# Who makes the low weight parts of the first block's output projections: VectorE in place of GpSimd

## The chip, the cores and the metric

The kernel runs on one core of one Trainium2 chip. The metric is the device time of one execution in microseconds (us). PE is TensorE, DVE is VectorE, ACT is ScalarE, POOL is GpSimd and SP is the engine that issues most DMAs.

## The reference, cut to what matters

Two blocks run over 256 rows of 1024 features, in fp32. Only the end of the first block's token mixer is touched by the change:

```python
def token_mixer(h, p, attend):
    z = h @ p['w_in'] + p['b_in']
    ...
    y_hy = hyena(z[..., COL_HY:COL_Q], p) @ p['w_hy_out']        # 512 x 1024
    y_na = attend(q, k, v).reshape(B, L, D_NA) @ p['w_na_out']   # 512 x 1024
    gate = jax.nn.sigmoid(z[..., COL_G_HY:N_PROJ])
    merged = gate[..., :D_MODEL] * y_hy + gate[..., D_MODEL:] * y_na
    return merged @ p['w_out']                                   # 1024 x 1024

x_next = x + g1 * token_mixer(h, p, attend_latent)
x_next = x_next + g2 * peer(modulate(x_next, norm2_g, sh2, sc2), p)
```

`g1`, `g2`, `sh2` and `sc2` come from `silu(c) @ w_ada`. A second block (attention, a state space layer and a gated FFN, two layers of them) follows.

## The kernel before

**Split products.** fp32 weights and activations are split in a high part (`w_hi`, `a_hi`, a rounded copy) and a low part (`w_lo`, `a_lo`, what is left), and a product is three matmuls: hi by hi, lo by hi, hi by lo (line 807, `product`). A weight chunk is 128 x 1024 values. Its way is: SP loads it to a ring `wring` of 6 places, ACT copies it to `w_hi` (line 1272), then POOL (two halves, lines 2535 and 2537) or DVE (one instruction, line 1636) subtracts to make `w_lo`. `w_hi` and `w_lo` have 4 places each. Before the change DVE makes the low parts of `w2_up` and `w2_dn` alone, both in the second block, and POOL all others.

**The order of chunks.** One list (`weight_order`) sets the order for SP, ACT, POOL, DVE and PE. Around the change it is, with hy, na and wo for the chunks of `w_hy_out`, `w_na_out` and `w_out`, and d24 to d31 for the last eight chunks of `w_adaT`:

hy0 hy1 d24 hy2 hy3 d25 na0 na1 d26 na2 na3 d27 wo0 d28 wo1 d29 wo2 d30 wo3 d31 wo4 wo5 wo6 wo7, then the 16 chunks of `w_pq` (pq0 and on).

The d chunks are not split. DVE alone uses each, in a "dot" (line 1990, a multiply and a sum over 1024 values, in place in `wring`). SP works strictly through the list. Before it loads chunk number c it waits until chunk c - 6 has left the ring, that is until its low part is made (line 768 is the load) or, for a d chunk, until its dot is done. So SP loads d26 only after dot 24, na2 behind d26; d27 only after dot 25, wo0 behind d27; wo1 only after dot 26, wo2 behind it; d31 only after dot 28.

**The order on each engine.** The low parts are put into an engine's program by a `SplitStream`: at each wait of that engine for a step of PE (`due`), all low parts are inserted whose places in the two rings are free by that step. The engine then executes in its program's order, and where the high part of a chunk isn't there it stands. On DVE the work of this stretch is: the reads of the gate banks (line 1979), dots 21 to 23, the reads of mix 0 and 1 (line 2037), dot 24, mix 2 and 3, dot 25, mix 4 and 5 (lines 2039 and 2041, which add to `merged`), dot 26, mix 6 and 7, dot 27, eight low parts `a_lo` of the turned `merged` (line 1704), dots 28 to 31, and the four reads of wout (line 2056, 2059). On PE it is: 24 matmuls for mix 0 and 1 with hy0 and hy1, and likewise mix 2 and 3 (hy2, hy3), mix 4 and 5 (na0, na1), mix 6 and 7 (na2, na3); then transposes of `merged` (mT, line 862), wout 0 and 1 in four steps of 12 matmuls (wo0 to wo3, with the second half of the transposes between wo1 and wo2), wout 2 and 3 (wo4 to wo7). The high parts on ACT stand in one go before the copy `a_hi` of mT 0 (up to wo2), so ACT doesn't wait for DVE there.

Of the kernel before, what the change touches and what calls it, by code (L numbers as in the profile page):

```python
# [401 lines left out]
def build(nc, d, where, out):  # L402
# [7 lines left out]
    wplan = weight_order(turn)  # L410
# [88 lines left out]
    lo_ready_v = S("weights_lo_ready_vector")  # L499
    low_turn, low_counts = {}, {"pool": 0, "vector": 0}  # L500
    for n_, c_ in enumerate(split_chunks):
        who = "vector" if wplan[c_][0] in ("w2_up", "w2_dn") else "pool"
        low_counts[who] += 1
        low_turn[n_] = (who, low_counts[who])

# [2098 lines left out]
```

How the kernel before makes its waits and increments, by code:

```python
    def settle(self):  # L398
        self.eng.wait_ge(*self.last)
# [146 lines left out]
    def wait_filled(eng, name, i):  # L546
        due(eng, name, i)
        eng.wait_ge(psum_filled, turn[(name, i)] + 1)
# [4 lines left out]
    def wait_read(eng, name, i):  # L553
        due(eng, name, i)
        eng.wait_ge(*read_value(name, i))
# [189 lines left out]
    def finish(sp):  # L745
        for t in range(TT):
            sp.wait_ge(S("out_ready"), t + 1)
            sp.dma_start(out[:, t, :], x[:, t, :]).then_inc(S("out_stored"), 16)
        sp.wait_ge(S("out_stored"), 16 * TT)
# [2 lines left out]
    @block.sync  # L752
    def _(sp):
        for c, (name, l, i, n, *_) in enumerate(wplan):
            if c == 4:
                sp.dma_start(consts[:], d["consts"]).then_inc(S("consts_in"), 16)
            if c == 4 * ADA_FIRST:
                sp.dma_start(x[:], d["x"].rearrange("p (a b) -> p a b", b=D)).then_inc(S("x_in"), 16)
            if second_block <= c < second_block + RING:
                sp.wait_ge(S("pair_used"), wring_freed(c % RING))
                sp.wait_ge(S("pair_dot"), PICKS - 1)
            if c >= RING:
                if c - RING in split_turn:
                    sp.wait_ge(*low_done(split_turn[c - RING]))
                else:
                    sp.wait_ge(*used(c - RING))
            src = d[name][i] if l is None else d[name][l, i]
            sp.dma_start(wring[:, c % RING, 0:n], src).then_inc(weights_in[c % RING], 16)
        finish(sp)
# [2 lines left out]
    @block.tensor  # L772
# [115 lines left out]
        pe.wait_ge(S("c_ready"), 1)
        for i in range(3):
```

## Time and profile before

| | us |
|---|---|
| median of three runs | 2325.16 (2323.0 to 2326.46) |
| time of the profiled execution | 2326.6 |
| its span | 2324.7 |
| busy: PE, DVE, ACT, POOL | 2033.3, 1359.5, 1002.6, 1050.1 |

The span is the time between the first and the last instruction of the profiled execution; 1.9 us of its time lie outside it. The stretch that the change touches lies between 325 and 412 us of the span. Of a matmul the profile shows a modelled end, so PE's pace is read from the distance of starts.

### The profile page before, as it was taken

The page shows a single profiled execution, that of the slowest core. Times are in us where ns is not written, and L with a number is a line of the kernel's source. Part 1 is how long each engine was busy: PE and PEld are TensorE (multiplying, and loading weights), DVE is VectorE, ACT ScalarE, POOL GpSimd, SP SyncE. Part 2 cuts the span into 40 slices and gives each one's busy share as a digit, 9 for nine tenths or more (in the row PEclk, how much of TensorE's full clock was granted, in tenths as well). Part 3 has the DMA queues.
Part 4 walks back from the last instruction along what each step waited for, and adds up shares of the span by engine and source line. Part 5 has one row for each costly group of instructions (what it writes and reads, how often), then busy time and mean ns, then how long its engine had stood idle before and what let it go on. Part 6 is the DMA issues. An engine that isn't in the chain of part 4 may idle for free.

```text
span 2324.7 us, 27013 instructions
## 1 busy us (share of the span) xinstructions
PE 2033.3 (87%) x9644; PEld 1490.2 (64%) x9644; DVE 1359.5 (58%) x2720; ACT 1002.6 (43%) x1806; POOL 1050.1 (45%) x844
## 2 busy tenths in 40 slices
PE   7898988877777878787899898999999998988998
PEld 1676666843333333333698677789988976778997
DVE  3676664476666676665256545167753673425776
ACT  2431443431221212121445677355564466745555
POOL 1362446754444444442587538710037854773000
PEclk9898998999989998899999999999999999999999
DMA  9232556399999999999554344445544533445553
GB/s 342 65 122 68 202 188 209 98 408 421 421 421 421 421 421 421 421 421 418 170 172 147 127 134 156 145 163 182 190 158 164 185 100 127 156 152 165 189 190 109
DMA packets 111446, 534.39 MB, mean 230 GB/s; under 512 B 12496, under 2 KB 12880, under 8 KB 77904
## 3 DMA queue, kind: packets, MB, share of 16 engines
q1 hardware_dynamic: 67104, 244.72, 31.5%
q0 software_dynamic: 38720, 275.96, 28.8%
q10 hardware_dynamic: 5488, 11.98, 1.5%
q8 instruction: 77, 1.26, 0.2%
q14 instruction: 57, 0.47, 0.1%
HBM read 531.49 MB, written 1.11 MB: 229 GB/s over the span
## 4 chain that ended last, share of the span: by engine, by line
PE 54%; DMA 25%; ACT 7%; DVE 6%; POOL 4%; issue 4%; ACTq 0%; SPq 0%; DVEq 0%; POOLq 0%
PE psum L807 52%; DMA pair_rows<-in_peer_uv,arena 10%; DMA arena<-in_peer_uv,arena 6%; DMA wring<-in_peer_uv,arena 5%; ACT w_hi L1272 2%; POOL w_lo L2537 2%; POOL w_lo L2535 2%; PE psum L862 1%; ACT arena L1283 1%; ACT arena L1575 1%; DMA dve_junk<-acs_rows 1%; DVE arena L1711 1%; ACT arena L1520 1%; DMA wring<-in_w_in_hy 1%; DMA wring<-in_w_out 1%
## 5 line engine op out<-in xcount | busy, mean ns | idle before, releaser
L2535 POOL TENSOR_TENSOR w_lo<-wring,w_hi 128x512 fp32r<-128x512 f32 x282 | 384.0, 1362 | 627.1 <-ACT w_hi L1272 585.4
L1272 ACT ACTIVATE w_hi<-wring 128x1024 fp32r<-128x1024 f32 (+1 forms) x414 | 431.0, 1052 | 312.5 <-PE psum L807 270.3
L807 PE MATMUL psum<-w_hi,a_hi 128*128 128x512 f32 (+1 forms) x1056 | 426.8, 404 | 56.0 <-POOL w_lo L2537 43.3
L807 PE MATMUL psum<-arena 128*128 128x512 f32 (+7 forms) x1142 | 349.2, 465 | 81.5 <-ACT arena L1464 41.8
L807 PE MATMUL psum<-w_lo,a_hi 128*128 128x512 f32 (+1 forms) x1056 | 415.6, 394 | 0.0
L807 PE MATMUL psum<-w_hi,a_lo 128*128 128x512 f32 (+1 forms) x1056 | 415.2, 393 | 0.0
L2537 POOL TENSOR_TENSOR w_lo<-wring,w_hi 128x512 fp32r<-128x512 f32 x282 | 391.8, 1389 | 0.0
L807 PE MATMUL psum<-a_hi,w_hi 128*128 128x256 f32 x1312 | 375.4, 286 | 8.7 <-POOL w_lo L2537 4.1
L807 PE MATMUL psum<-a_lo,w_hi 128*128 128x256 f32 x1312 | 373.4, 285 | 0.0
L807 PE MATMUL psum<-a_hi,w_lo 128*128 128x256 f32 x1312 | 373.2, 284 | 0.0
L807 PEld LDWEIGHTS psum<-arena 128*128 128x128 f32 (+2 forms) x1142 | 189.4, 204 | 227.0 <-issue 165.4
L807 PE MATMUL psum<-pair_rows,arena 128*128 128x512 f32 x512 | 257.0, 655 | 64.2 <-ACT arena L1464 64.2
L807 PEld LDWEIGHTS psum<-w_hi,a_hi 128*128 128x128 f32 x1056 | 203.9, 193 | 110.9 <-POOL w_lo L2537 31.0
L807 PEld LDWEIGHTS psum<-a_hi,w_hi 128*128 128x128 f32 x1312 | 254.3, 194 | 11.7 <-POOL w_lo L2537 4.5
L807 PEld LDWEIGHTS psum<-a_lo,w_hi 128*128 128x128 f32 x1312 | 254.4, 194 | 0.7
L807 PEld LDWEIGHTS psum<-a_hi,w_lo 128*128 128x128 f32 x1312 | 254.0, 194 | 0.0
L807 PEld LDWEIGHTS psum<-pair_rows,arena 128*128 128x128 f32 x512 | 104.8, 210 | 213.6 <-issue 125.0
L807 PEld LDWEIGHTS psum<-w_lo,a_hi 128*128 128x128 f32 x1056 | 204.0, 193 | 42.3 <-issue 2.9
L807 PEld LDWEIGHTS psum<-w_hi,a_lo 128*128 128x128 f32 x1056 | 203.1, 192 | 42.8
L2576 POOL DMA_INDIRECT pair_rows<-in_peer_uv,arena x128 | 140.6, 1099 | 173.8 <-PE psum L807 169.6
L1636 DVE TENSOR_TENSOR w_lo<-wring,w_hi 128x1024 fp32r<-128x1024 f32 x132 | 161.6, 1224 | 60.3 <-ACT w_hi L1272 56.7
L1459 ACT ACTIVATE arena<-arena 128x4 f32<-128x4 f32 (+1 forms) x66 | 13.6, 206 | 338.5 <-DVE arena L2171 338.5
(251 smaller groups left out, 2379.1 us busy)
## 6 DMA issues: line engine op xcount, KB each, us to landing
wring<-in_w_up SPq DMA_DIRECT2D x88, 512.0 KB, 3.4
wring<-in_w_xbc SPq DMA_DIRECT2D x48, 512.0 KB, 3.3
wring<-in_w_dn SPq DMA_DIRECT2D x44, 512.0 KB, 3.3
wring<-in_w_adaT SPq DMA_DIRECT2D x32, 512.0 KB, 4.2
wring<-in_w_qkv SPq DMA_DIRECT2D x32, 512.0 KB, 3.5
wring<-in_w_z SPq DMA_DIRECT2D x32, 512.0 KB, 3.3
wring<-in_w_g SPq DMA_DIRECT2D x32, 512.0 KB, 3.4
wring<-in_w_ps SPq DMA_DIRECT2D x32, 512.0 KB, 3.3
```

The lines of the kernel that those rows point to most:

```text
L807: mm = lambda o, a, b, start, stop: nc.tensor.matmul(o, a, b, start=start, stop=stop, skip_group_check=True)
L862: m = nc.tensor.transpose(o[0:s.shape[-1], j * n:(j + 1) * n], s, ident[0:n, 0:n])
L1272: a.reaches(A(w_hi[:, n % SPLIT_RING, 0:width], wring[:, c % RING, 0:width], ACT.Copy), hi_ready, n + 1)
L1283: a.reaches(A(out_, in_, func, **kw), *read_value(name, i))
L1459: a.reaches(A(pact[:, cols_q], pdot[:, cols_q], ACT.Gelu), S("gelu_ready"), q + 1)
L1520: a.done(A(pr[:, h, 0:n_keys], pr[:, h, 0:n_keys], ACT.Exp, bias=amax2[:, h:h + 1], accum_out=asum2[:, h:h + 1]))
L1575: a.done(A(Lm[:, i % 2, (4 * half + j) * P:(4 * half + j + 1) * P], rows[:, j * P:(j + 1) * P], ACT.Relu, bias=acs_s[:, h:h + 1], scale=-1.0))
L1636: v.reaches(T.tensor_tensor(w_lo[:, r, 0:width], wring[:, c % RING, 0:width], w_hi[:, r, 0:width].bitcast(F32), ALU.subtract), *low_done(n))
L1711: v.done(T.tensor_tensor(o, a_, b_, op))
L2535: nc.gpsimd.tensor_tensor(w_lo[:, r, 0:half], wring[:, c % RING, 0:half], w_hi[:, r, 0:half].bitcast(F32), ALU.subtract)
L2537: nc.gpsimd.tensor_tensor(w_lo[:, r, half:width], wring[:, c % RING, half:width], w_hi[:, r, half:width].bitcast(F32), ALU.subtract).then_ ...
L2576: pool.indirect_dma_start(out=pair(n), out_offset=None, in_=d["peer_uv"], in_offset=bass.IndirectOffsetOnAxis(ap=pidx[:, g, j:j + 1], axis ...
```

## The change

```diff
--- before.py
+++ after.py
@@ -499,7 +499,7 @@
     lo_ready_v = S("weights_lo_ready_vector")
     low_turn, low_counts = {}, {"pool": 0, "vector": 0}
     for n_, c_ in enumerate(split_chunks):
-        who = "vector" if wplan[c_][0] in ("w2_up", "w2_dn") else "pool"
+        who = "vector" if wplan[c_][0] in ("w_hy_out", "w_na_out", "w_out", "w2_up", "w2_dn") else "pool"
         low_counts[who] += 1
         low_turn[n_] = (who, low_counts[who])
 
```

The low parts of 16 chunks (hy0 to hy3, na0 to na3, wo0 to wo7) go from POOL to DVE. Where they stand in DVE's program follows from the rule of `SplitStream`. Nothing else is changed; PE, ACT and SP have the same programs, but for the semaphore that says that a low part is there.

On DVE, in the stretch of mix 0 to 3. The rows at line 1636 are low parts; line 1711 and 2027 close the columns of `w_adaT`, line 2037 reads mix 0 and 1 and then mix 2 and 3, line 1990 is a dot with the read of its sum, line 2039 and 2041 read mix 4:

```order
 L1711 TENSOR_TENSOR small_values<-small_values,cols 128x24
 L2027 SCALAR_TENSOR_TENSOR small_values<-small_values,cols 128x8
+L1636 TENSOR_TENSOR w_lo<-wring,w_hi 128x1024 x3
 L2037 TENSOR_TENSOR arena<-psum,arena 128x512 x2
 L1990 ISA wring,small_values<-wring,dve_junk 128x1024
 L1990 ISA small_values 128x1
+L1636 TENSOR_TENSOR w_lo<-wring,w_hi 128x1024 x2
 L2037 TENSOR_TENSOR arena<-psum,arena 128x512 x2
 L1990 ISA wring,small_values<-wring,dve_junk 128x1024
 L1990 ISA small_values 128x1
+L1636 TENSOR_TENSOR w_lo<-wring,w_hi 128x1024 x2
 L2039 TENSOR_TENSOR arena<-psum,arena 128x512
```

The low parts of hy2, hy3 and na0 now stand ahead of the read of mix 0; those of na1 and na2 between dot 24 and the read of mix 2; those of na3 and wo0 between dot 25 and the read of mix 4. Ahead of these, the low parts of hy0 and hy1 stand before the read of gate 6. Behind them, that of wo1 stands between dot 26 and mix 6, and that of wo2 between dot 27 and the first `a_lo`.

On DVE, at the end of the dots: line 1990 is dot 31, lines 2056 and 2059 read wout 0 and 1 into x:

```order
 L1990 ISA wring,small_values<-wring,dve_junk 128x1024
 L1990 ISA small_values 128x1
+L1636 TENSOR_TENSOR w_lo<-wring,w_hi 128x1024 x4
 L2056 TENSOR_TENSOR dve_junk<-psum,arena 128x512
 L2059 TENSOR_TENSOR x_rows<-x_rows,dve_junk 128x512
 L2056 TENSOR_TENSOR dve_junk<-psum,arena 128x512
 L2059 TENSOR_TENSOR x_rows<-x_rows,dve_junk 128x512
+L1636 TENSOR_TENSOR w_lo<-wring,w_hi 128x1024
```

The low parts of wo3 to wo6 now stand behind dot 31 and ahead of the read of wout 0, that of wo7 ahead of the read of wout 2.

## Rows read from the trace of the kernel before

**Rows 1.** page, whole execution: line engine op out<-in xcount | busy, mean ns | idle before

```profile
L2535 POOL TENSOR_TENSOR w_lo<-wring,w_hi 128x512 fp32r<-128x512 f32 x282 | 384.0, 1362 | 627.1 <-ACT w_hi L1272 585.4
...
L1636 DVE TENSOR_TENSOR w_lo<-wring,w_hi 128x1024 fp32r<-128x1024 f32 x132 | 161.6, 1224 | 60.3 <-ACT w_hi L1272 56.7
```

**Rows 2.** timeline of PE, 348 to 397 us: start, took, what, idle before

```profile
348.12 0.77 PE L807 MATMUL psum<-w_hi,a_hi 128*128 128x512 f32 x1 [3.92 <-POOL w_lo L2537]
...
353.30 0.39 PE L807 MATMUL psum<-w_hi,a_hi 128*128 128x512 f32 x1
353.53 0.39 PE L807 MATMUL psum<-w_lo,a_hi 128*128 128x512 f32 x1
...
374.85 0.77 PE L807 MATMUL psum<-w_hi,a_hi 128*128 128x512 f32 x1 [5.09 <-DVE a_lo L1704]
...
391.30 0.77 PE L807 MATMUL psum<-w_hi,a_hi 128*128 128x512 f32 x1 [3.47 <-POOL w_lo L2537]
...
397.12 0.47 PE L807 MATMUL psum<-w_hi,a_hi 128*128 128x512 f32 x1 [1.49 <-POOL w_lo L2537]
```

**Rows 3.** stretches: length, PE, PEld, DVE, ACT, POOL busy (x), PEclk, DMA share, GB/s

```profile
348.00:353.00 5.00, 4.88 (x12) 3.84 (x13) 0.00 (x0) 1.55 (x2) 5.00 (x5) 0.50 0.89 274
353.00:356.00 3.00, 3.00 (x14) 2.50 (x13) 0.69 (x1) 1.06 (x1) 3.00 (x3) 0.97 0.18 71
```

**Rows 4.** timeline of SP, the weight loads, 346 to 387 us

```profile
346.89 0.33 SPq L768 DMA_DIRECT2D wring<-in_w_adaT  x1
...
359.44 1.42 SPq L768 DMA_DIRECT2D wring<-in_w_out  x1
...
364.47 0.33 SPq L768 DMA_DIRECT2D wring<-in_w_out  x1
...
365.32 0.43 SPq L768 DMA_DIRECT2D wring<-in_w_out  x1
...
386.56 0.33 SPq L768 DMA_DIRECT2D wring<-in_w_adaT  x1
```

**Rows 5.** timeline of ACT, the high parts, 343 to 372 us

```profile
343.38 1.04 ACT L1272 ACTIVATE w_hi<-wring 128x1024 fp32r<-128x1024 f32 x1
344.78 1.06 ACT L1272 ACTIVATE w_hi<-wring 128x1024 fp32r<-128x1024 f32 x1 [0.35 <-DMA wring<-in_w_hy_out]
347.43 1.06 ACT L1272 ACTIVATE w_hi<-wring 128x1024 fp32r<-128x1024 f32 x1 [1.60 <-DMA wring<-in_w_na_out]
...
365.44 1.06 ACT L1272 ACTIVATE w_hi<-wring 128x1024 fp32r<-128x1024 f32 x1 [8.07 <-DMA wring<-in_w_out]
368.21 1.06 ACT L1272 ACTIVATE w_hi<-wring 128x1024 fp32r<-128x1024 f32 x1 [1.71 <-DMA wring<-in_w_out]
371.77 1.06 ACT L1272 ACTIVATE w_hi<-wring 128x1024 fp32r<-128x1024 f32 x1 [2.50 <-DMA wring<-in_w_out]
```

**Rows 6.** timeline of DVE, 338 to 392 us

```profile
337.99 0.43 DVE L1704 TENSOR_TENSOR a_lo<-psum,a_hi 64x256 fp32r<-64x256 f32 x1 [3.91 <-ACT a_hi L1279]
...
343.51 1.42 DVE L2037 TENSOR_TENSOR arena<-psum,arena 128x512 f32<-128x512 f32 x2 [1.12 <-ACT arena L1424]
344.85 2.01 DVE L1990 CUSTOM_DVE_ANT_0 wring<-wring,dve_junk 128x1024 f32<-128x1024 f32 x1
...
356.86 2.18 DVE L1990 CUSTOM_DVE_ANT_0 wring<-wring,dve_junk 128x1024 f32<-128x1024 f32 x1
...
360.33 0.69 DVE L2039 TENSOR_TENSOR arena<-psum,arena 128x512 f32<-128x512 f32 x1 [1.29 <-PE psum L807]
...
363.22 1.22 DVE L1990 CUSTOM_DVE_ANT_0 wring<-wring,dve_junk 128x1024 f32<-128x1024 f32 x1
...
373.33 1.42 DVE L1704 TENSOR_TENSOR a_lo<-psum,a_hi 128x256 fp32r<-128x256 f32 x4 [2.25 <-ACT a_hi L1279]
...
391.68 1.22 DVE L1990 CUSTOM_DVE_ANT_0 wring<-wring,dve_junk 128x1024 f32<-128x1024 f32 x1 [2.86 <-DMA wring<-in_w_adaT]
```

**Rows 7.** chain that ended last, 315 to 480 us: start, took, what

```profile
433.75 12.66 PE psum L807 x104
```

## Prediction, made before the run

> **What bounds the kernel now.** I read the page first, then the timeline of PE in the touched stretch, then those of SP, ACT and DVE there. On the page a low part costs POOL two instructions of 1362 and 1389 ns, and DVE one of 1224 ns [rows 1]: the reader is to see that DVE does the same work in less than half the time. In the stretch from 325 to 412 us, PE waits three times for POOL's low parts, 8.9 us in all: 3.92 us ahead of mix 2, 3.47 ahead of wo3, 1.49 ahead of wout 2 and 3. The fourth long wait, 5.09 us ahead of wout 0, is for `a_lo` [rows 2]. Behind the stretch nothing can take up a delay: the chain that ended last goes on through PE's matmuls for pq [rows 7]. So a shift of wout 3's end is a shift of the whole.
>
> A second reading decides the case. SP's loads are released one by one: d26 is issued at 346.89, just as dot 24 (344.85 + 2.01 = 346.86) ends; d31 at 386.56 [rows 4, 6]. A round trip of a chunk is from its issue to the start of its high part. I read three: wo0 359.44 to 365.44, 6.0; wo1 364.47 to 368.21, 3.74; wo2 365.32 to 371.77, 6.45 [rows 4, 5]. That of d31 is 386.56 to 391.68, 5.1 [rows 4, 6]. Before, only POOL and PE stood behind these trips, and POOL issues no load of the ring. After, DVE stands behind them, with the dots that release the next load further down its own program.
>
> **The change part by part.** A low part costs DVE 1.22 us, with 0.08 from the high part's end to its start.
>
> hy0 and hy1: nothing. DVE is idle 3.91 us ahead of 337.99 [rows 6], and 2 x 1.22 = 2.4 us fit in with the gate reads behind them. Without that cover they would cost 2.4 us.
>
> Mix 0 and 1. High parts end at 344.42 (hy2), 345.84 (hy3) and 348.49 (na0) [rows 5]. Low parts: 344.5 to 345.7, 345.9 to 347.15, 348.57 to 349.8. PE gets hy2 at 345.85 rather than 348.12, a gain of 2.3 us for the moment, and fills mix 3 by about 351.3. But the reads of mix 0 and 1, which began at 343.51 and take 1.42 [rows 6], begin at 349.8 and end at 351.2, and dot 24 ends at 352.4 (its undisturbed duration is 1.22, that at 363.22 [rows 6]), where it ended at 346.86. **5.5 us late.**
>
> Trip of na2. SP issues d26 at 352.45 and na2 at 352.8. DVE makes the low part of na1 (to 353.7) and stands before that of na2. Its trip is not in the rows alike; the nearest is that of wo0, second behind a d chunk too, 6.0 with a third chunk beside it. I take 5.9: high part 358.7 to 359.8, low part to 361.1. Bounds: 3.74 and 6.45. The reads of mix 2 and 3 end at 362.5, dot 25 at 363.7. Before it ended at 356.86 + 2.18 = 359.04 [rows 6]: **4.7 us late**.
>
> Trip of wo0. SP issues d27 at 363.75, wo0 at 364.1. High part 370.0 to 371.1 by the 6.0 of before; DVE makes na3 meanwhile and ends wo0's low part at 372.4. Only then come the reads and sums of mix 4 and 5: from 360.33 to 363.22 they took 2.9 [rows 6], I take 2.8. They end at 375.2, dot 26 at 376.4, where it ended at 363.22 + 1.22 = 364.4: **12.0 us late**. PE's work for mix 4 to 7 (filled by 369) is not on this path any more.
>
> Trip of wo1. Issued at 376.45, high part 380.2 to 381.3 (3.74), low part to 382.6. Mix 6 and 7: 2.8, to 385.4. Dot 27 to 386.6. The high part of wo2, issued at 377.3, ends at 384.8 (6.45 + 1.06), so the low part is made 386.65 to 387.9, and the first four `a_lo`, 1.42 us [rows 6], end at 389.3. PE starts wout 0 at 389.4 instead of 374.85: **14.5 us late**.
>
> wo0 to wo2 on PE, the second four `a_lo`, dots 28 to 30 and the issue of d31 keep their distances. Dot 31 begins at 391.68 + 14.5 = 406.2 and ends at 407.4, and only behind it comes wo3's low part, to 408.7. PE starts wo3 at 408.8, before at 391.30: **17.5 us late**; POOL had made it beside the dots.
>
> End. wo3's 12 matmuls took from 391.30 to 397.12 - 1.49 = 395.63, 4.33 us; all at the lower clock of 1.2 GHz they take 12 x 0.42 = 5.1: between 348 and 353 us, at a granted clock of 0.50, 12 of them fill 5 us [rows 3]. I take 4.7, to 413.5. wo4, wo5 and wo6 are there at 410.0, 411.2 and 412.4, so the wait of 1.49 is gone, and wout 2 begins at 413.5 against 397.12: **16.4 us late**. wo7 stands behind the reads of wout 0 and 1 and its high part; by 419 it is made, and PE needs it three quarters on, at 421.7: nothing, and what it is late beyond 2.7 us would be paid in full.
>
> POOL: 32 instructions fewer. Its low parts of pq have four chunks of lead; no gain. What SP loads later (pq0 from 391 to some 409) is not needed before 430: nothing; this cover is some 15 us.
>
> **Sum:** 2326.6 of the profiled execution + 16.4 = 2343.0. The median stands 1.4 below that execution: 2325.2 + 16.4 = **2341.6**. Bounds: the trips of na2 and wo0 at 3.74 instead of 5.9 and 6.0 take away 2.2 each, d31's at 3.74 another 1.4: +10.6. At 6.45 they add 1, wo1's at 5.9 adds 2.2, the lower clock through 0.4: +20. So 2335.8 to 2345.2 for this case alone.
>
> **A rule against the trace.** DVE's dot takes 2.01 and 2.18 us where POOL makes low parts, and 1.22 where it doesn't [rows 6]. The Trainium skill, page "SBUF — State Buffer", section "Who interferes with whom", states that a DVE instruction with two SBUF inputs contends with a GpSimd instruction that reads SBUF, and that the loser waits for the whole instruction; by that rule, the trace agrees. The two dots alone would be 0.79 + 0.96 = 1.8 us shorter, 2323.4 if it were all that changed, and it is part of the first rival.
>
> **Rivals.**
> A, faster. The waits of PE for low parts shrink because DVE is quicker, and the two disturb each other no more. mix 2 starts 2.3 us earlier; if the wait of 1.65 left there lets the clock stay, 12 matmuls gain 12 x (0.42 - 0.23) = 2.3, by the distance of the starts at 353.30 and 353.53 [rows 2]; the 1.49 at wout 2 goes; the dots give 1.8. Together -7.9: 2317. For it speaks that every one of these waits names POOL [rows 2]; the wait of 1.49 us ahead of wout 2 left the matmuls behind it at full pace. It decides if na2 and wo0 land before DVE comes to them. Against it: na2 can't be issued before dot 24 ends, which is one low part (1.2 us) ahead of na2's on DVE, and no trip is under 3.7 [rows 4, 5]. Chance 7%.
> B, hardly slower. The delay stays at the 4.7 us of dot 25, as one trip alone is seen and DVE catches up with the full banks of mix 4 to 7 behind it: 2329.9, with +0 to +9 around it. For it speaks that the 5.5 us of dot 24 shrink to 4.7 at dot 25. It decides if wo0's trip is done when DVE comes to it, 2.7 us after dot 25 (two low parts and what lies between); against it, no trip is under 3.7. Chance 12%, of which 5 within 0.2%.
> C, slower still. A further trip: `a_lo` waits for wo2 behind a slower wo1, and PE's lower clock lasts into wout 2: +20 to +26, 2348. Chance 7%.
> That the order would be another than written is out: the program fixes it.
>
> **How the numbers follow.** The forecast has 74%, with 2341.6; A 7, B 12, C 7. 0.2% is 4.7 us, about what a measurement can tell. Slower by more: 74 + 7 + 7 of B = 88%. Within: 5%. Faster: 7%. The range leaves out A, most of B and the upper end of C: 2332 to 2347.5.
>
> **What would show it.** In the profile after: DVE at line 1636 waiting for ACT's `w_hi` three times, some 5 us each, ahead of mix 2, mix 4 and mix 6, and each time a load of SP issued just before; dot 24 ending near 352, dot 25 near 364, dot 26 near 376; PE starting wout 0 near 389 and wout 2 near 413; the stretch after 430 the same, shifted. Wrong if trips are much shorter than 5 us, if the starts of wout 2 shift by under 10 us, or if a later stretch gives time back.

## The result

The changed kernel takes 2336.5 us (median of six runs, 2332.5 to 2340.4) against 2324.4 for the one before (six runs, 2322.4 to 2332.9). The medians differ by 12.1 us. The ratio of the times, which I use for every comparison below, is 1.0043, with a 95% interval of 1.0025 to 1.006: +10.0 us, between +5.8 and +14.

To compare traces I use one **stretch**: from PE's start on mix 0 to ACT's first instruction at line 1316, which reads the first transposes of the new x. Its ends in the profile before are, as start, duration and instruction:

```profile
338.52 0.47 PE L807 MATMUL psum<-w_hi,a_hi 128*128 128x512 f32 x1 [1.05 <-issue]
...
415.01 3.76 ACT L1316 ACTIVATE a_hi<-psum,small_values 128x256 fp32r<-128x256 f32 x8 [2.10 <-PE psum L862]
```

That is 76.49 us. In the profile after, PE starts mix 0 at 336.39, and the end is:

```profile
422.88 3.76 ACT L1316 ACTIVATE a_hi<-psum,small_values 128x256 fp32r<-128x256 f32 x8 [0.82 <-PE psum L862]
```

86.49 us: **+10.0**. The two spans differ by 5.9 only: this profile of before had reached mix 0 2.1 us later, and it took 2.0 us more behind the stretch (1909.7 against 1907.7). Ahead of mix 0 the change moves only the low parts of hy0 and hy1, and in e3_wo and e6_dots_early_pool, which leave these on POOL as before, mix 0 is reached at 336.08 and 335.38. Behind the stretch the thirteen profiled executions of this document took between 1907.5 and 1917.7 us. So both are scatter between executions, as far as one execution of each kernel can tell.

Inside the stretch the scatter is smaller. Four kernels have the same programs up to the end of dot 24 (the change, e2_hy_na, e4_four_back and e11_wo1_back); it comes 13.95, 14.60, 13.67 and 14.30 us behind mix 0. Differences of the stretch under 1 us are therefore not read as effects.

### The profile page after: what moved, and what is told of

The parts are those of the page before. It is cut to its first block, busy times and chain, and to the rows that moved or that the text cites. A ratio compares the mean times of both kernels' runs of the same rounds, so it can differ in the third digit from the quotient of the medians.

```text
span 2330.6 us, 26998 instructions
## 1 busy us (share of the span) xinstructions
PE 2022.7 (87%) x9644; PEld 1484.8 (64%) x9644; DVE 1382.0 (59%) x2736; ACT 1003.1 (43%) x1806; POOL 1004.4 (43%) x812
## 4 chain that ended last, share of the span: by engine, by line
PE 54%; DMA 24%; ACT 7%; DVE 7%; issue 4%; POOL 4%; ACTq 0%; another core or an unknown queue 0%; SPq 0%; DVEq 0%; POOLq 0%
PE psum L807 52%; DMA pair_rows<-in_peer_uv,arena 10%; DMA arena<-in_peer_uv,arena 7%; DMA wring<-in_peer_uv,arena 4%; ACT w_hi L1272 2%; POOL w_lo L2537 2%; POOL w_lo L2535 2%; PE psum L862 2%; ACT arena L1283 1%; ACT arena L1575 1%; DMA dve_junk<-acs_rows 1%; DMA wring<-in_w_ada 1%; ACT arena L1520 1%; DVE arena L1711 1%; DVE arena L2455 1%
## 5 line engine op out<-in xcount | busy, mean ns | idle before, releaser
L2535 POOL TENSOR_TENSOR w_lo<-wring,w_hi 128x512 fp32r<-128x512 f32 x266 | 360.6, 1356 | 619.2 <-ACT w_hi L1272 574.4
L2537 POOL TENSOR_TENSOR w_lo<-wring,w_hi 128x512 fp32r<-128x512 f32 x266 | 369.9, 1391 | 0.0
L807 PE MATMUL psum<-pair_rows,arena 128*128 128x512 f32 x512 | 250.1, 641 | 71.1 <-ACT arena L1464 71.1
L1636 DVE TENSOR_TENSOR w_lo<-wring,w_hi 128x1024 fp32r<-128x1024 f32 x148 | 181.2, 1224 | 82.6 <-ACT w_hi L1272 78.9
```

What stands on the lines that cost most here:

```text
L807: mm = lambda o, a, b, start, stop: nc.tensor.matmul(o, a, b, start=start, stop=stop, skip_group_check=True)
L1636: v.reaches(T.tensor_tensor(w_lo[:, r, 0:width], wring[:, c % RING, 0:width], w_hi[:, r, 0:width].bitcast(F32), ALU.subtract), *low_done(n))
L2535: nc.gpsimd.tensor_tensor(w_lo[:, r, 0:half], wring[:, c % RING, 0:half], w_hi[:, r, 0:half].bitcast(F32), ALU.subtract)
L2537: nc.gpsimd.tensor_tensor(w_lo[:, r, half:width], wring[:, c % RING, half:width], w_hi[:, r, half:width].bitcast(F32), ALU.subtract).then_ ...
```

## The profile after

PE, from mix 0 to wout 0, each with its idle time in brackets; the rows answer to [rows 2]:

```profile
336.39 0.47 PE L807 MATMUL psum<-w_hi,a_hi 128*128 128x512 f32 x1 [1.05 <-issue]
...
343.77 0.47 PE L807 MATMUL psum<-w_hi,a_hi 128*128 128x512 f32 x1 [1.66 <-DVE w_lo L1636]
...
357.69 0.47 PE L807 MATMUL psum<-w_hi,a_hi 128*128 128x512 f32 x1 [2.78 <-DVE w_lo L1636]
...
383.11 0.77 PE L807 MATMUL psum<-w_hi,a_hi 128*128 128x512 f32 x1 [7.96 <-DVE a_lo L1704]
```

mix 2 starts 7.38 us behind mix 0, where it was 9.60. This is the gain of the faster low parts, 2.2 us, and the matmuls behind the wait of 1.66 us keep their pace. Then it is lost: wout 0 starts 46.72 us behind mix 0, where it was 36.33. The reason is on DVE. Its low parts and dots, which answer to [rows 6]:

```profile
349.13 1.21 DVE L1990 CUSTOM_DVE_ANT_0 wring<-wring,dve_junk 128x1024 f32<-128x1024 f32 x1
...
356.32 1.23 DVE L1636 TENSOR_TENSOR w_lo<-wring,w_hi 128x1024 fp32r<-128x1024 f32 x1 [4.83 <-ACT w_hi L1272]
...
358.66 1.22 DVE L1990 CUSTOM_DVE_ANT_0 wring<-wring,dve_junk 128x1024 f32<-128x1024 f32 x1
...
365.83 1.22 DVE L1636 TENSOR_TENSOR w_lo<-wring,w_hi 128x1024 fp32r<-128x1024 f32 x1 [4.81 <-ACT w_hi L1272]
...
369.62 1.22 DVE L1990 CUSTOM_DVE_ANT_0 wring<-wring,dve_junk 128x1024 f32<-128x1024 f32 x1
...
375.52 1.23 DVE L1636 TENSOR_TENSOR w_lo<-wring,w_hi 128x1024 fp32r<-128x1024 f32 x1 [4.67 <-ACT w_hi L1272]
...
398.75 1.23 DVE L1990 CUSTOM_DVE_ANT_0 wring<-wring,dve_junk 128x1024 f32<-128x1024 f32 x1 [2.63 <-DMA wring<-in_w_adaT]
...
400.02 1.22 DVE L1636 TENSOR_TENSOR w_lo<-wring,w_hi 128x1024 fp32r<-128x1024 f32 x1
```

Three times line 1636 waits 4.7 to 4.8 us for a high part: for na2, wo0 and wo1. Each time SP had issued the load only when the dot just ahead in DVE's own program had ended (rows that answer to [rows 4]):

```profile
350.38 0.33 SPq L768 DMA_DIRECT2D wring<-in_w_adaT  x1
350.76 0.91 SPq L768 DMA_DIRECT2D wring<-in_w_na_out  x2
359.91 0.33 SPq L768 DMA_DIRECT2D wring<-in_w_adaT  x1
360.29 0.43 SPq L768 DMA_DIRECT2D wring<-in_w_out  x1
...
370.88 0.33 SPq L768 DMA_DIRECT2D wring<-in_w_out  x1
371.25 0.43 SPq L768 DMA_DIRECT2D wring<-in_w_adaT  x1
371.73 0.43 SPq L768 DMA_DIRECT2D wring<-in_w_out  x1
...
393.85 0.33 SPq L768 DMA_DIRECT2D wring<-in_w_adaT  x1
```

Dot 24 begins at 349.13 and ends at 350.34; d26 is issued at 350.38, na2 at 350.76. Dot 25 ends at 359.88; d27 at 359.91, wo0 at 360.29. Dot 26 ends at 370.84; wo1 at 370.88. ACT's high parts, which answer to [rows 5], give the trips (from the issue of a load to the start of the high part):

```profile
355.23 1.06 ACT L1272 ACTIVATE w_hi<-wring 128x1024 fp32r<-128x1024 f32 x1 [7.36 <-DMA wring<-in_w_na_out]
...
364.74 1.06 ACT L1272 ACTIVATE w_hi<-wring 128x1024 fp32r<-128x1024 f32 x1 [7.21 <-DMA wring<-in_w_out]
374.43 1.06 ACT L1272 ACTIVATE w_hi<-wring 128x1024 fp32r<-128x1024 f32 x1 [8.63 <-DMA wring<-in_w_out]
377.04 1.06 ACT L1272 ACTIVATE w_hi<-wring 128x1024 fp32r<-128x1024 f32 x1 [1.55 <-DMA wring<-in_w_out]
```

na2 4.47 us (350.76 to 355.23), wo0 4.45 (360.29 to 364.74), wo1 3.55, wo2 5.31 (371.73 to 377.04); d31 4.9 (393.85 to 398.75). In all PE waits in the stretch for (total, times, longest):

```profile
PE psum L807 <- DVE w_lo L1636: 10.7, 3, 6.3
PE psum L807 <- DVE a_lo L1704: 9.0, 2, 8.0
PE psum L862 <- DVE arena L2041: 4.8, 1, 4.8
```

Together 24.5 us, against 14.7 for the waits of the same kind before (8.9 for POOL's low parts and 5.8 for `a_lo`): 9.8 us more.

PE around wo3 and the start of wout 2:

```profile
401.39 0.77 PE L807 MATMUL psum<-w_hi,a_hi 128*128 128x512 f32 x1 [6.26 <-DVE w_lo L1636]
...
406.22 0.51 PE L807 MATMUL psum<-w_hi,a_lo 128*128 128x512 f32 x1
406.58 0.40 PE L807 MATMUL psum<-w_hi,a_hi 128*128 128x512 f32 x1
```

wo3 starts 65.00 us behind mix 0 (before 52.78), wout 2 70.19 (before 58.60).

## The experiments

Each kernel is compared with the one before by the ratio of its time and by the stretch of its profile. Three explanations are set against each other. By the **trip theory**, the loss is DVE waiting for round trips of loads that its own dots release. By the **load theory**, it is the work of the low parts on DVE itself. By the **contention theory**, what counts is that POOL and DVE slow each other.

| kernel | stretch, us | against 76.49 | ratio of time (95%) |
|---|---|---|---|
| the change | 86.49 | +10.0 | 1.0043 (1.0025 to 1.006) |
| e1_hy | 74.89 | -1.6 | 1.0004 (0.999 to 1.0017) |
| e2_hy_na | 78.81 | +2.3 | 1.0017 (1.0004 to 1.003) |
| e3_wo | 85.99 | +9.5 | 1.0058 (1.0041 to 1.0075) |
| e4_four_back | 76.53 | 0.0 | 1.002 (1.0008 to 1.0031) |
| e5_dots_early | 68.50 | -8.0 | 0.9971 (0.9956 to 0.9986) |
| e6_dots_early_pool | 72.17 | -4.3 | 0.9969 (0.9957 to 0.9981) |
| e7_hy_dots_early | 68.95 | -7.5 | 0.9972 (0.9957 to 0.9986) |
| e8_ballast | 86.10 | +9.6 | 1.0039 (1.0024 to 1.0054) |
| e9_ballast_reduce | 76.59 | +0.1 | 1.0005 (0.9993 to 1.0017) |
| e10_mixed | 67.73 | -8.8 | 0.9952 (0.9936 to 0.9967) |
| e11_wo1_back | 85.92 | +9.4 | 1.0036 (1.0021 to 1.005) |

The stretch is of one execution each. It and the ratio agree within 5 us, with the largest gaps in e4_four_back (0.0 against +4.7) and e3_wo (+9.5 against +13.5).

**Parts of the change.** e1_hy, e2_hy_na, e3_wo and e4_four_back change nothing but the choice of the engine in the line of the change. Shortened (in the code the chunks are listed one by one, besides w2_up and w2_dn):

```diff
-who = "vector" if wplan[c_][0] in ("w2_up", "w2_dn") else "pool"
+who = "vector" for these and for:
+# e1: hy0 to hy3    e2: hy0 to hy3, na0 to na3    e3: wo0 to wo7
+# e4: all 16 but na2, wo0, wo1, wo3               e11: all 16 but wo1
```

> Only the low parts of hy0 to hy3 are made by VectorE; na and wo stay on GpSimd. I compare the stretch from PE's start on mix 0 to ACT's first instruction at line 1316: 76.5 us before, 86.5 after the whole change. Trip theory (VectorE stands behind the round trips of chunks whose load its own dots release): no such trip stands behind hy, hy2 is there 2.3 us earlier, so the stretch shrinks by 3 to 6 us and the time is 2319 to 2322. Load theory (each low part on VectorE costs by its work): a quarter of +10, so +2.5 us. Contention theory (what counts is that GpSimd and VectorE disturb each other): -1 to 0.

Measured: stretch -1.6, time within noise (2326.9 against 2325.7). The load theory's +2.5 did not come, nor the gain of 3 to 6 us that I expected by the trip theory; nearest was the contention theory with -1 to 0, so this run alone does not decide between these two. PE in e1_hy:

```profile
343.58 0.47 PE L807 MATMUL psum<-w_hi,a_hi 128*128 128x512 f32 x1 [1.66 <-DVE w_lo L1636]
...
350.33 0.47 PE L807 MATMUL psum<-w_hi,a_hi 128*128 128x512 f32 x1 [1.02 <-POOL w_lo L2537]
...
370.45 0.77 PE L807 MATMUL psum<-w_hi,a_hi 128*128 128x512 f32 x1 [4.87 <-DVE a_lo L1704]
```

mix 2 starts as early as after the whole change, but na0 at 350.33, and the two after it, wait for POOL again, and the wait ahead of wout 0 stays 4.87 us. Dot 26, which releases the load of wo2, ends only 1.2 us earlier than before (24.7 us behind mix 0 against 25.9), and wo2's high part stands on ACT ahead of what wout 0 needs. Faster low parts alone gain 1.6 us in this stretch, and nothing that the time shows.

> The low parts of hy and na are made by VectorE, those of wo by GpSimd. Trip theory: dot 24 comes 5.6 us late as after the whole change, na2's trip (4.5 us) is seen once, dot 25 is 3 us late, and no trip of wo stands in the way: the stretch is 2 to 3 us longer than before (78.5 to 79.5). Load theory: half of +10, so +5 us.

Measured: stretch +2.3, time +0.17%. As the trip theory had it (78.5 to 79.5), and under the load theory's +5; the choice for na, with na2's trip in it, costs 3.9 us over e1_hy.

> Only the low parts of wo0 to wo7 are made by VectorE. Trip theory: the trips of wo0 and wo1 are both paid, and dot 31's place ahead of wo3 too: the stretch is 7 to 8.6 us longer than before. Load theory: half of +10, so +5 us. Its sum with the run in which only hy moves, about +10 or less, tells that na adds little by itself.

Measured: stretch +9.5, time +0.58%, above both expectations. The low parts of wo alone cost about as much as all 16: here too DVE waits 4.68 us for wo1, and 7.97 us for wo0, since it came there earlier. The parts add up to 2.3 + 9.5 = 11.8, against 10.0 together.

> As the whole change, but the four low parts whose chunk's load hangs on a dot just ahead or that stand behind one (na2, wo0, wo1, wo3) are made by GpSimd again; 12 of 16 stay on VectorE. Trip theory: VectorE no longer stands for a load that it has only just released, so the time falls back to that of before or 1 to 4 us below it (stretch 72.5 to 76). Load theory: three quarters of +10, so +7.5 us.

Measured: stretch back to 76.53, time +0.2%. With 12 of 16 low parts still on DVE the loss in the stretch is gone, against the +7.5 of the load theory; by the time half of it is left. The gain of 1 to 4 us didn't come. The edit doesn't take every trip out of DVE's program, as its expectation had it: the low parts of na3 and of wo2 still stand behind loads that dots 24 and 26 release:

```profile
357.61 2.34 DVE L1636 TENSOR_TENSOR w_lo<-wring,w_hi 128x1024 fp32r<-128x1024 f32 x1 [3.78 <-ACT w_hi L1272]
...
371.90 1.23 DVE L1636 TENSOR_TENSOR w_lo<-wring,w_hi 128x1024 fp32r<-128x1024 f32 x1 [2.89 <-ACT w_hi L1272]
```

na3's waits 3.78 us, and then takes 2.34 us instead of 1.22 while POOL makes na2's. wo2's waits 2.89 us, just ahead of the first `a_lo`, for which PE waits 5.57 us.

**The order of the dots.** e5_dots_early is the change, e6_dots_early_pool the kernel before, e7_hy_dots_early the e1 choice, each with dots 24 to 28 one place earlier (`...` stands for unchanged lines):

```diff
     def late_dot(name, i):
-            for n, place in enumerate(LATE_AFTER):
+            for n, place in enumerate([None] + LATE_AFTER[:4] + [LATE_AFTER[4]] * 3):
...
+        ada_dots(ADA_DOTS - LATE_DOTS, ADA_DOTS - LATE_DOTS + 1)
         for n in range(8):
             src, half, t = n // 4, n // 2 % 2, n % 2
```

> All 16 low parts on VectorE as in the change, but each of the dots 24 to 28 stands one place earlier in VectorE's program (24 ahead of mix 0, 25 behind mix 1, 26 behind mix 3, 27 behind mix 5, 28 behind mix 7), so that the loads they release are under way while VectorE works. Same instructions, other order. Trip theory: na2, wo0, wo1 and wo3 are there when VectorE comes to them; the stretch from PE's start on mix 0 to ACT's first instruction at line 1316 is 69 to 72 us (after 86.5, before 76.5), the time 2318 to 2321. Load theory: VectorE's work is the same, so it stays near 86.5.

Measured: stretch 68.5, just below the range that I expected, time -0.29%. **The same 16 low parts on the same engine go from +10.0 to -8.0 us.** DVE and SP in this kernel:

```profile
350.10 1.21 DVE L1990 CUSTOM_DVE_ANT_0 wring<-wring,dve_junk 128x1024 f32<-128x1024 f32 x1
...
351.24 2.35 DVE L1636 TENSOR_TENSOR w_lo<-wring,w_hi 128x1024 fp32r<-128x1024 f32 x2
...
354.71 1.21 DVE L1990 CUSTOM_DVE_ANT_0 wring<-wring,dve_junk 128x1024 f32<-128x1024 f32 x1
...
357.31 1.23 DVE L1636 TENSOR_TENSOR w_lo<-wring,w_hi 128x1024 fp32r<-128x1024 f32 x1 [0.24 <-ACT w_hi L1272]
...
361.11 1.22 DVE L1990 CUSTOM_DVE_ANT_0 wring<-wring,dve_junk 128x1024 f32<-128x1024 f32 x1
```

```profile
343.14 0.33 SPq L768 DMA_DIRECT2D wring<-in_w_adaT  x1
344.28 2.39 SPq L768 DMA_DIRECT2D wring<-in_w_na_out  x2
351.35 0.33 SPq L768 DMA_DIRECT2D wring<-in_w_adaT  x1
351.72 0.43 SPq L768 DMA_DIRECT2D wring<-in_w_out  x1
```

d26 is issued at 343.14 and na2 behind it from 344.28 on, more than four us before mix 0 is read (348.89); the low parts of na1 and na2 at 351.24 follow each other without a wait, and wo0's at 357.31 waits 0.24 us.

> The kernel before (low parts on GpSimd) with the dots 24 to 28 one place earlier. Trip theory: the 5.1 us wait for wo2's copies ahead of wout 0 shrinks by 4, d31 and wo4 are there earlier: stretch 70.5 to 73, time 2319 to 2322. If it falls as much as the run with all low parts on VectorE does, the order of the dots and not the engine is what pays. A theory by which only VectorE's low parts suffer from the dots' places expects no change here.

Measured: stretch 72.17, time -0.31%. As expected: the order of the dots pays 4.3 us with POOL too, and 18.0 with DVE (86.49 to 68.50). So the late dots were a cost before too, and the change made it four times as dear. In the whole time the two can't be told apart (0.9969 and 0.9971); in the stretch, of one execution each, DVE is 3.7 us ahead.

> Low parts of hy0 to hy3 on VectorE, the others on GpSimd, dots 24 to 28 one place earlier. Expected as the sum of the two: stretch 69 to 71.5, time 2317 to 2321.

Measured: stretch 68.95, time -0.28%; the stretch is at the low end of what was expected. With four low parts on DVE it is within half a microsecond of e5_dots_early with sixteen, so once the dots come early the other twelve bring nothing that can be seen.

**Work without waits.** e8_ballast and e9_ballast_reduce leave every low part on POOL and add on DVE, at the same 16 places, an instruction that waits for nobody (both edits are shown in one here, each kernel has the line that is marked with its name):

```diff
         def weights_low(n, c):
+            if wplan[c][0] in ("w_hy_out", "w_na_out", "w_out"):
+                v.settle()
+                v.done(T.tensor_tensor(half, half, half, ALU.max))        # e8, half = x[:, :, 512:D]
+                v.done(T.tensor_reduce(sm(1008, 1), x[:, 0, :], AX, ALU.max))  # e9, in its place
+                return
             if low_turn[n][0] != "vector":
                 return
```

> The kernel before, GpSimd makes all low parts; VectorE executes, at each of the 16 places where the change puts a low part, an instruction of the same kind and size (two SBUF inputs, 1024 values) on x that leaves x as it is and waits for nobody. It tells VectorE's work from its waits. Trip theory: the work lies in VectorE's idle time, or is paid only where it is on the path (three in a row ahead of mix 0, one or two elsewhere): stretch 76.5 to 81. Load theory: about 86.5.

Measured: stretch 86.1, time +0.39%: **my expectation missed**, and by itself this run spoke for the load theory. But the instruction took 1882 ns, not 1220 (line, op, names, count | busy, mean ns | idle before), and POOL's first halves 1862 instead of 1498 ns before, in this stretch:

```profile
L1635 DVE TENSOR_TENSOR x_rows<-x_rows 128x1024 f32<-128x1024 f32 x16 | 30.1, 1882 | 1.8 <-ACT arena L1424 1.1
```

```profile
L2540 POOL TENSOR_TENSOR w_lo<-wring,w_hi 128x512 fp32r<-128x512 f32 x16 | 29.8, 1862 | 21.7 <-ACT w_hi L1272 21.7
```

So the two engines slowed each other, and the run mixes the load with contention. e9 tells them apart, as its instruction reads one input only:

> As the ballast run (GpSimd makes all low parts, VectorE has 16 extra instructions at the places of the low parts), but the extra instruction is a maximum over 1024 values with one SBUF input. The first ballast took 2.2 us each where GpSimd worked beside it, instead of 1.22, and the stretch came to 86.1. If it was the mutual slowing of two engines, the extra instructions now take about 1.2 us each and GpSimd's are not stretched: stretch 77.5 to 80. If VectorE's work alone costs it (load theory): about 86.

Measured: stretch 76.59, time +0.05% (within noise):

```profile
L1634 DVE TENSOR_REDUCE small_values<-x_rows 128x1 f32<-128x1024 f32 x16 | 19.5, 1220 | 1.8 <-ACT arena L1424 1.1
```

```profile
L2539 POOL TENSOR_TENSOR w_lo<-wring,w_hi 128x512 fp32r<-128x512 f32 x19 | 27.1, 1425 | 26.6 <-ACT w_hi L1272 26.6
```

16 instructions, 19.5 us of work on DVE, at the places of the low parts, cost 0.1 us, less than the 1 to 3.5 us that I expected. After the change the low parts are 16 x 1.22 us too. So DVE's work is not what costs 10 us; the load theory falls. Nor is it contention: after the change POOL makes no low part between 323.4 and 411.4 us, and each of DVE's sixteen takes 1.22 to 1.23 us.

**One trip taken away.**

> The whole change, but wo1's low part is made by GpSimd. VectorE's wait of 4.7 us ahead of mix 6 goes. But wo2's copy, whose load is released by the same dot 26, ends 8 us behind that dot, so the first a_lo comes about 2 us earlier, not 4.7 + 1.2: stretch 84 to 85, time 2 us below that of the change. If waits simply add up, it is 80.6.

Measured: stretch 85.92, above the 84 to 85 that I expected, time +0.36%. wout 0 starts 44.65 us behind mix 0 against 46.72, 2.1 earlier as expected, but wo3 starts 64.33 against 65.00: most is given back between, where PE's matmuls for wout 0 take longer and dot 31, which waits for its load, starts only 0.7 us earlier. Taking a wait of 4.7 us from DVE thus gave 0.6 us in the stretch, which is within the scatter, and far from the 80.6 of waits that add up: another trip of the same dot stands right behind it (DVE waits 3.37 us for wo2 there).

**A version meant to beat both.** e10_mixed has the early dots, but dot 28 only between the two groups of four `a_lo`, and makes wo0 to wo2 on POOL. Shortened, with dot 24 moved as in e5_dots_early:

```diff
-who = "vector" if wplan[c_][0] in ("w2_up", "w2_dn") else "pool"
+who = "vector" for these and for hy0 to hy3, na0 to na3, wo3 to wo7
...
-            for n, place in enumerate(LATE_AFTER):
+            for n, place in enumerate([None] + LATE_AFTER[:3] + [("mT", 3)] + [LATE_AFTER[4]] * 3):
```

> A version meant to beat both: low parts of hy, na and wo3 to wo7 on VectorE, wo0 to wo2 on GpSimd; dots 24 to 27 one place earlier, dot 28 between the two groups of four a_lo. Trip theory: no load released by VectorE is waited for by VectorE, and three low parts and one dot leave the chain ahead of wout 0: stretch 64 to 67, time 2313 to 2318. A theory in which GpSimd and VectorE side by side cost most expects no gain over 68.5.

Measured: 2318.6 us against 2328.1, ratio 0.9952 (0.9936 to 0.9967): the lowest ratio of all, and faster than before. Over e5_dots_early (0.9956 to 0.9986) and e6_dots_early_pool (0.9957 to 0.9981) it isn't shown to be faster, as the intervals overlap, and its stretch is 0.8 us below that of e5_dots_early, within the scatter. The stretch of 67.73 is 0.7 over what I expected. wout 0 starts 30.33 us behind mix 0 (before 36.33), with this wait:

```profile
367.78 0.76 PE L807 MATMUL psum<-w_hi,a_hi 128*128 128x512 f32 x1 [3.57 <-DVE a_lo L1704]
```

## Why the prediction was right, and where it was off

The forecast was slower, by 16.4 us, with a range of 2332 to 2347.5; it came slower by 10.0 (ratio), at 2336.5. The mechanism is the one that was written down; its size was not. The +10.0 lies just below the +10.6 to +20 that the sum gave as its own bounds (the medians, +12.1, lie inside); that the range reached down to 2332 left room for it. By the steps, all behind PE's start on mix 0, in us of delay against the profile before:

| step | predicted | measured |
|---|---|---|
| end of dot 24 | 5.5 | 5.6 (13.95 against 8.34) |
| end of dot 25 | 4.7 | 3.0 (23.49 against 20.52) |
| end of dot 26 | 12.0 | 8.5 (34.45 against 25.92) |
| start of wout 0 | 14.5 | 10.4 (46.72 against 36.33) |
| start of wo3 | 17.5 | 12.2 (65.00 against 52.78) |
| start of wout 2 | 16.4 | 11.6 (70.19 against 58.60) |
| end of the stretch | 16.4 | 10.0 |

**hy0, hy1: right.** No delay at mix 0.

**Dot 24: right** to 0.1 us; the low parts of hy2, hy3 and na0 ahead of the reads cost what was worked out.

**The trips: mis-sized.** The terms that failed are na2's trip, 5.9 us in the sum and 4.47 measured, and wo0's, 6.0 and 4.45: together 3.0 us. I took both from the trip of wo0 before, and overlooked what [rows 4] show beside it: there SP's issue itself took 1.42 us, and 0.43 after the change. That would be 1.0 of the 1.55 us by which wo0's trip is shorter; where the rest comes from is not shown. The other half microsecond of shortfall up to dot 26 is spread over the reads and the dots (two reads of mix took 1.29 us, 1.42 in the sum).

**wo1, wo2: the shape right, the size off.** From dot 26 to wout 0 13.0 us were predicted and 12.3 came. wo1's trip was 3.55 and not 3.74, mix 6 and 7 took 2.66 and not 2.8, and the rest is spread over the instructions between. wo2's trip of 5.31, not 6.45, did nothing: its high part ended at 378.10, 2.4 us before DVE came to it. e11_wo1_back shows that both trips lie over each other, as the sum had them.

**Dot 31 ahead of wo3: right in kind.** DVE makes wo3's low part right behind dot 31, and PE waits 6.26 us for it. Between wout 0 and wo3 19.4 us were predicted and 18.3 came. The sum kept the distances of before, but PE's first 24 matmuls of wout 0 and 1 took 6.9 us and not 8.2, as the distance of their starts fell from 0.43 to 0.23 us after six of them and before only after twelve.

**The end: one term missing.** Predicted was that POOL's lighter load gives nothing behind wout 2. From wout 2 to the end the stretch took 16.30 us, before 17.89: 1.6 less. The term that was put at nothing is what DVE gains when POOL is not at work beside it. DVE scales x there:

```profile
420.13 0.75 DVE L1662 TENSOR_SCALAR arena<-x_rows,small_values 128x1024 f32<-128x1024 f32 x1
...
421.34 0.75 DVE L1662 TENSOR_SCALAR arena<-x_rows,small_values 128x1024 f32<-128x1024 f32 x1
```

POOL makes no low part between 419.5 and 422.1 us. Before, it made them all through this place, and each of the two took 1.56 us:

```profile
410.99 1.56 DVE L1662 TENSOR_SCALAR arena<-x_rows,small_values 128x1024 f32<-128x1024 f32 x1
```

From the start of the first to PE's transposes of x it was 3.3 us, and 2.0 after, which is 1.3 of the 1.6. That this is lasting and not luck of where POOL's pauses fell isn't shown: in e2_hy_na too both took 0.75 us, in e4_four_back one of the two. Against this gain, wo3's 12 matmuls took 5.2 us, where the sum had 4.7 and 5.1 at most.

**Its own signs.** DVE waited three times for a high part, near 5 us each, as was written. Two of the signs of being wrong were touched: the start of wout 2 shifted by 11.6 us when counted from mix 0, but by 9.5 on the clock of the profiles (406.58 against 397.12), where 10 was the least; and the end of the stretch gave 1.6 us back.

**The rivals.** A (faster) fell: the gain at mix 2 came (2.2 us), but DVE waits for the loads it has released. e5_dots_early meets the condition that it named, that na2 and wo0 land before DVE comes to them, and is faster: -8.0. That A had -7.9 is luck. Its terms were the faster low parts, PE's clock and the dots, while the early dots alone give 4.3 of the 8.0 (e6_dots_early_pool). B (one trip alone, hardly slower) did not come for the whole change; its size is what e2_hy_na gives, where wo stays on POOL: +2.3. C fell too: it needed +20 to +26, and PE was back at a granted clock of 1.00 from 406.5 to 410 us, as wout 2 began. The contention that A counted with is real. The Trainium skill, page "SBUF — State Buffer", section "Who interferes with whom", says that `tensor_reduce` never contends with GpSimd on trn2, while a `tensor_tensor` with both inputs in SBUF contends with GpSimd's reads. The traces agree on both: 1.22 us each in e9, a mean of 1.88 in e8.

**Open.** In e4_four_back the stretch is as before, but the time of twelve runs 0.2% above (0.08 to 0.31%). In its profile 1914.1 us lie behind the stretch, 4.4 more than before, but that lies within the scatter of this part, so one execution can't tell if the edit costs them. The same holds for e3_wo (1917.7). The stretches are of one execution each.

## What to carry to other kernels

Before work goes to a faster engine, ask what that engine releases: if its own later instruction needs the load that its own earlier instruction lets go, the whole round trip (3.6 to 5.3 us for 512 KB after this change) stands in its program, however fast it is. Then the cure is the order: release early, consume late; moving five dots one place turned +10.0 us into -8.0 in the stretch, and the time from +0.43% to -0.29%. And price a trip as a range with both ends in the sum, since waits that hang on one release can lie over each other, as wo1's and wo2's did, and then taking one away gives little.

## What the runs showed of the hardware that was not expected

Two-input fp32 work of DVE and of POOL side by side slows both: 1.22 to 1.88 us for 1024 values on DVE and 1.50 to 1.86 for 512 on POOL (means over the stretch, where POOL's 1.50 already holds some that a dot had slowed), and 16 such instructions that wait for nobody cost 9.6 us in e8_ballast; the same number with one input, 1.22 us each, cost 0.1. A `tensor_scalar` of 1024 fp32 values took 0.75 us with POOL idle (after the change) and 1.57 with POOL at work (e9_ballast_reduce). PE's granted clock after the change (length, busy PE, PEld, DVE, ACT, POOL, PEclk, DMA share, GB/s):

```profile
343.00:348.00 5.00, 4.23 (x19) 3.53 (x20) 3.15 (x4) 2.90 (x3) 0.00 (x0) 1.00 0.61 250
357.00:362.00 5.00, 4.31 (x12) 3.51 (x13) 4.02 (x6) 0.53 (x1) 0.00 (x0) 0.67 0.23 48
383.00:386.00 3.00, 2.89 (x7) 2.34 (x8) 0.00 (x1) 0.00 (x0) 0.00 (x0) 0.50 0.58 234
401.50:406.00 4.50, 4.50 (x11) 3.53 (x12) 4.27 (x4) 2.18 (x3) 0.00 (x0) 0.50 1.00 400
```

It was at its upper level of 2.4 GHz in the row with the wait of 1.66 us, at 1.2 GHz for part of the row with that of 2.78, and at 0.50, the level of 1.2 GHz, in the rows just behind those of 7.96 and 6.26 us.
